# A chunked mLSTM recurrence: scores kept for a chunk's second visit, output transposes moved, numerator banks released one by one

## The diff under test

ScalarE copies the scores of a first visit from PSUM to SBUF (`keep_scores`, ahead of the exponentials of the same unit), and the second visit multiplies its decays with that copy; its score matmuls are gone. `turn(u-2)` stands at the end of `back(u)`, behind the state sums, where it stood between the two numerator products. VectorE signals `hs` after each of the three numerator banks, and TensorE waits bank by bank, with the heads in the order of the banks.

```diff
+        scores = at("scores", H_HI, [P, 8, 2, 4, CH])
+        first_of = {units[u][1]: x_index[u] for u in x_units if u not in second}
+        by_bank = ((0, 2, 4), (1, 3, 5), (6, 7))
 # TensorE
-                if n >= 2:
+                if n >= 2 and u not in sec_index:
                     i = x_index[u]
-                    done = sum(1 for v in second if v <= u - 4)
                     if i >= 1:
                         pe.wait_ge(sem("sd_ready"), i)
-                    if done:
-                        pe.wait_ge(sem("glo_ready"), done)
+                        pe.wait_ge(sem("scores_kept"), KEPT_BASE + i)
...
-                    if i >= 1:
-                        pe.wait_ge(sem("hs_ready"), i)
                     pe.wait_ge(sem("state_ready"), 4 * (u - 1))
-                    for h in range(HEADS):
-                        pair, par = h // 2, h % 2
-                        pe.matmul(num_of(h), dmat[:, i % 4, h, :], vch[:, v_slot[u], h, :],
-                                  start=(h in (0, 1, 6)), stop=False, skip_group_check=True)
-                    if u >= 2:
-                        turn(u - 2)
+                    for g, heads in enumerate(by_bank):
+                        if i >= 1:
+                            pe.wait_ge(sem("hs_ready"), 3 * (i - 1) + g + 1)
+                        for h in heads:
+                            pe.matmul(num_of(h), dmat[:, i % 4, h, :], vch[:, v_slot[u], h, :],
+                                      start=(h in (0, 1, 6)), stop=False, skip_group_check=True)
...
                 if u >= carried:
+                    turn(u - 2)
                     return
...
                 mm.then_inc(sem("unit_done"), 1)
+                turn(u - 2)
 # ScalarE
+            def keep_scores(u):
+                if u in x_index and u not in sec_index:
+                    if x_index[u] == 0:
+                        act.wait_ge(sem("vo_done"), len(evacs))
+                    act.wait_ge(sem("s_done"), x_index[u] + 1)
+                    act.activation(scores[:, units[u][1] - 2].rearrange("p par pair t -> p (par pair t)"), bank(0, 1024), ACT.Copy)\
+                        .then_inc(sem("scores_kept"), 1)
...
                 if u + 1 < len(units):
+                    keep_scores(u + 1)
                     decay(u + 1)
                 if u >= 2:
                     turned(u - 2)
 # VectorE
-                    dve.wait_ge(sem("s_done"), i + 1)
-                    dve.tensor_tensor(by_half(dmat[:, x_index[u] % 4]), by_half(dmat[:, x_index[u] % 4]),
-                                      bank(0, 1024).rearrange("p (par pair t) -> p par pair t", par=2, t=CH), ALU.mult).then_inc(sem("sd_ready"), 1)
+                    if u in sec_index:
+                        dve.wait_ge(sem("scores_kept"), KEPT_BASE + first_of[n] + 1)
+                        product = scores[:, n - 2]
+                    else:
+                        dve.wait_ge(sem("s_done"), i + 1)
+                        product = bank(0, 1024).rearrange("p (par pair t) -> p par pair t", par=2, t=CH)
+                    dve.tensor_tensor(by_half(dmat[:, x_index[u] % 4]), by_half(dmat[:, x_index[u] % 4]), product, ALU.mult).then_inc(sem("sd_ready"), 1)
...
-                        for h in range(HEADS):
-                            src = num[:, h % 2, h // 2, 0:P] if h < 6 else num2[:, h - 6, 0:P]
-                            ins = dve.scalar_tensor_tensor(hs[:, n - 2, P * h:P * h + P], src, dens[:, 2, h:h + 1],
-                                                           hs[:, n - 2, P * h:P * h + P], ALU.mult, ALU.add)
-                        ins.then_inc(sem("hs_ready"), 1)
+                        for heads in by_bank:
+                            for h in heads:
+                                src = num[:, h % 2, h // 2, 0:P] if h < 6 else num2[:, h - 6, 0:P]
+                                ins = dve.scalar_tensor_tensor(hs[:, n - 2, P * h:P * h + P], src, dens[:, 2, h:h + 1],
+                                                               hs[:, n - 2, P * h:P * h + P], ALU.mult, ALU.add)
+                            ins.then_inc(sem("hs_ready"), 1)
```

More of the change, by code:

```diff
@@ L160 @@
 MODM_BASE = 80
+KEPT_BASE = 80
 def build(nc, a):
@@ L592, in build @@
             "s3": (("pool_low", 14), ("pre_lo", lows["x_pre2b"] + 19))},
-            {"down_w_high": 8, "down_a_high": 16, "down_w_low": 16, "down_a_low": 16, "pool_value": 16, "dve_value": 16,
+            {"down_w_high": 8, "down_a_high": 16, "down_w_low": 16, "down_a_low": 16, "pool_value": 16, "dve_value": 48,
              "step_done": 8, "evicted": 8, "res_added": 8, "half_pair0": 192, "half_pair1": 192, "half_pair2": 192, "half_pair3": 192,
@@ L659, in in_use @@
                 got = [("vo_done", evac_of[t][-1] + 1)]
-                return got + ([("num_done", len(x_units)), ("hs_ready", len(x_units))] if t >= len(MSEQ) - 2 else [])
+                return got + ([("num_done", len(x_units)), ("hs_ready", 3 * len(x_units))] if t >= len(MSEQ) - 2 else [])
             return [("mo_part", 8 + 3 * (K - K_MOUT + 1))]
@@ L1806, in turn @@
                 pe.wait_ge(sem("gated"), i + 1)
-                pe.wait_ge(sem("sd_ready"), sum(1 for v in x_units if v <= u + 3))
                 if i >= 1:
                     pe.wait_ge(sem("glo_ready"), i)
+                else:
+                    pe.wait_ge(sem("sd_ready"), len(first_of))
+                    pe.wait_ge(sem("scores_kept"), KEPT_BASE + len(first_of))
                 for h in range(HEADS):
@@ L3718, in back @@
                     if i >= 1:
-                        dve.wait_ge(sem("hs_ready"), i)
+                        dve.wait_ge(sem("hs_ready"), 3 * i)
                     num = ps[:, 2:5:2, 0:387].rearrange("p b (j v) -> p b j v", v=P + 1)
@@ L3743, in back @@
                             dve.tensor_tensor(dst[:, b_:6:2, :], num[:, b_, :, 0:P],
-                                              dens[:, 2, b_:6:2].unsqueeze(2).broadcast_to([P, 3, P]), ALU.mult)
+                                              dens[:, 2, b_:6:2].unsqueeze(2).broadcast_to([P, 3, P]), ALU.mult).then_inc(sem("hs_ready"), 1)
                         dve.tensor_tensor(dst[:, 6:8, :], num2[:, :, 0:P], dens[:, 2, 6:8].unsqueeze(2).broadcast_to([P, 2, P]), ALU.mult)\
@@ L4054, in _ @@
                         i = sec_index[v]
-                        pool.wait_ge(sem("hs_ready"), x_index[v] + 1)
+                        pool.wait_ge(sem("hs_ready"), 3 * (x_index[v] + 1))
                         pool.wait_ge(sem(f"o_in{i % 2}"), 16 * (i // 2 + 1))
```

## The computation

```python
def step(carry, xs):
    C, n, m = carry
    ...
    C_new = a[..., None, None] * C + e[..., None, None] * cc
    ...
s = jnp.einsum('bhctk,bhcsk->bhcts', q, k) * d_w
num = jnp.einsum('bhcts,bhcsv->bhctv', s, v) + a_t[..., None] * jnp.einsum('bhctk,bhckv->bhctv', q, c_prev)
den = jnp.sum(s, axis=-1) + a_t * jnp.einsum('bhctk,bhck->bhct', q, n_prev)
h = num / jnp.maximum(jnp.abs(den), jnp.exp(-m_t))[..., None]
...
hs = h_f + flip(h_b)
return (jax.nn.sigmoid(o) * hs) @ w_out
```

## The kernel as it stood

| | |
|---|---|
| time, median of 3 | 2297.99 us |
| the profiled execution: its own time, its span | 2295.55 us, 2293.7 us |
| busy share of PE, DVE, ACT, POOL | 96%, 66%, 44%, 45% |
| starts of the decayed-score products (L1777), units 4 to 11 | 1381.10, 1387.49, 1393.82, 1400.14, 1406.47, 1412.79, 1419.12, 1425.44 |
| the same, units 12 to 19 | 1431.76, 1438.59, 1445.47, 1453.88, 1463.79, 1472.09, 1480.40, 1490.35 |
| PE busy 1387.40 to 1438.00 (first visits), granted clock | 50.12 of 50.60 us, 1.00 |
| PE busy 1472.00 to 1480.30 (a second visit), granted clock | 6.59 of 8.30 us, 1.00 |

### One profiled run, no edit

The page is one execution under the profiler, slowest core; times in us unless marked ns, Lnnn a source line. Parts: engine busy times, 40 slices in busy tenths (PEclk is TensorE's granted clock), DMA queues, the critical chain, the costliest instruction groups (busy, mean ns, idle before and its releaser), DMA issues.

```text
span 2293.7 us, 35558 instructions
## 1 busy us (share of the span) xinstructions
PE 2206.8 (96%) x13230; PEld 1836.1 (80%) x13230; DVE 1517.5 (66%) x1994; ACT 1008.7 (44%) x1633; POOL 1023.8 (45%) x612
## 2 busy tenths in 40 slices
PE   7989999999999999999999999789999999999997
PEld 5657788888888889998899998667778888888885
DVE  5477566677797835465654727744677777888886
ACT  4654344444444455553532324333554444444443
POOL 0037667777500046662211115530498777771002
PEclk9999999999999999999999999989999999999998
DMA  8764432222382466534332346712212222228352
GB/s 342 253 226 165 162 131 85 82 83 82 110 317 67 165 243 226 177 129 162 116 113 80 104 140 191 251 56 74 74 50 83 81 82 82 110 99 292 129 175 101
DMA packets 123635, 326.32 MB, mean 142 GB/s; under 512 B 11376, under 2 KB 40816, under 8 KB 111216
## 3 DMA queue, kind: packets, MB, share of 16 engines
q1 hardware_dynamic: 105936, 299.35, 37.8%
q10 hardware_dynamic: 17568, 25.17, 3.0%
HBM read 269.82 MB, written 54.66 MB: 141 GB/s over the span
## 4 chain that ended last, share of the span: by engine, by line
PE 88%; DVE 3%; ACT 3%; DMA 2%; POOL 2%; issue 2%; ACTq 0%; SPq 0%; DVEq 0%; POOLq 0%
PE ps L1449 11%; PE ps L1451 11%; PE ps L1450 11%; PE ps L1079 6%; PE ps L1578 6%; PE ps L1081 6%; PE ps L1080 6%; PE ps L1579 6%; PE ps L1580 6%; PE ps L1622 3%; PE ps L1624 3%; PE ps L1623 3%; PE ps L1777 2%; PE ps L1217 1%; PE ps L1353 1%
## 5 line engine op out<-in xcount | busy, mean ns | idle before, releaser
L3120 DVE SCALAR_TENSOR_TENSOR acc<-ps,fcv,acc 128x945 f32<-128x945 f32 (+2 forms) x320 | 391.1, 1222 | 83.0 <-ACT acc L2299 49.6
L3865 POOL TENSOR_TENSOR w_lo<-raw,w_hi 128x2048 fp32r<-128x2048 f32 x36 | 170.2, 4728 | 374.8 <-ACT w_hi L2080 260.3
L3924 POOL TENSOR_TENSOR p_s_lo<-p_s_val,p_s_hi 128x512 fp32r<-128x512 f32 x160 | 242.8, 1527 | 116.1 <-ACT p_s_hi L2243 115.8
L1578 PE MATMUL ps<-da_hi,dw_hi 128*128 128x512 f32 x560 | 218.9, 391 | 0.0
L1579 PE MATMUL ps<-da_hi,dw_lo 128*128 128x512 f32 x560 | 218.1, 389 | 0.0
L1580 PE MATMUL ps<-da_lo,dw_hi 128*128 128x512 f32 x560 | 217.9, 389 | 0.0
L1622 PE MATMUL ps<-w_hi,hx_hi 128*128 128x256 f32 x512 | 145.4, 284 | 3.0 <-ACT stage L2652 3.0
L1623 PE MATMUL ps<-w_lo,hx_hi 128*128 128x256 f32 x512 | 144.9, 283 | 0.0
L1624 PE MATMUL ps<-w_hi,hx_lo 128*128 128x256 f32 x512 | 144.9, 283 | 0.0
L1578 PEld LDWEIGHTS ps<-da_hi,dw_hi 128*128 128x128 f32 x560 | 105.1, 188 | 23.4 <-issue 1.6
L1580 PEld LDWEIGHTS ps<-da_lo,dw_hi 128*128 128x128 f32 x560 | 105.1, 188 | 22.2
(11 more groups left out here) (515 smaller groups left out, 6502.0 us busy)
## 6 DMA issues: line engine op xcount, KB each, us to landing
f_raw<-in_ffn_w SPq DMA_DIRECT2D x25, 1024.0 KB, 5.0
modw<-in_modw SPq DMA_DIRECT2D x48, 512.0 KB, 8.4
raw<-in_ffn_w SPq DMA_DIRECT2D x23, 1024.0 KB, 5.0
a_scr<-fprod SPq DMA_DIRECT2D x40, 512.0 KB, 2.6
land_w<-in_ffn_w SPq DMA_DIRECT2D x40, 512.0 KB, 4.1
f_raw_b<-in_ffn_w SPq DMA_DIRECT2D x18, 1024.0 KB, 5.0
land_b<-a_scr SPq DMA_DIRECT2D x30, 512.0 KB, 5.0
raw<-in_mlstm_w SPq DMA_DIRECT2D x14, 1024.0 KB, 5.2
```

The source lines that it names most:

```text
L1578: pe.matmul(out, dw_hi[r][:, ws], da_hi[r][:], start=begins, stop=False, skip_group_check=True)
L3120: dve.scalar_tensor_tensor(out, src, cv[:, t:t + 1], out, ALU.mult, ALU.add).then_inc(sem("tap_done"), 1)
L3924: pool.tensor_tensor(p_lo[p][:], src, p_hi[p][:].bitcast(F32), ALU.subtract).then_inc(S.sem("lo_in"), 1)
```

## Expected

TensorE (6.33 us a unit) bounds first visits, a ring (8.3 us) second visits. Terms 17 + 1 - 3 + 6 + 1 = 22 us, perhaps 5 more for the clock: 2325 us, 2312 to 2345 in 8 of 10 cases.

## Timing with the edit

The kernel now needs 1.9% more time.

The changed kernel takes 2341.0 us (median of 4, 2339.74 to 2341.45) against 2298.32 us before in the same series: ratio 1.0188, 95% interval 1.0176 to 1.0200. It is 42.7 us slower. The profiled execution took 2341.02 us with a span of 2339.2 us.

What follows compares the result with a forecast made beforehand.

Steps and rivals of the forecast that it cites:

- both mechanisms: First visits: exponentials, product and state update wait behind the score copy; second visits: moved transposes lengthen the path to normalising.
- the lower clock: TensorE idles more, so its clock falls earlier than the existing fall to 0.83 near the end: perhaps 5 us more.
- the second visits: From unit 14 on, transposes behind product and state sums: net 2 us for four units, 6 us; about 1 in last two.
- 17 us of waiting on the first visits: Units 4 to 10: state sums start about 6.0 us after the scores, before 3.6; 2.4 us a unit more, 17 us.
- Unit 4: First of the first visits that the late exponentials lengthen: about 1 us more.
- the ring: Second visits' bound: numerator products, transposes, ScalarE's copy, VectorE's low part and hs, 8.3 us; the change adds about 3.3.
- The gain of 3 us in units 11 to 13: Second visits where TensorE is the limit: dropped score matmuls (1.1 us) with bank-by-bank release save about 3 us.
- the forecast 1.3 for the released banks: Second visits from unit 14: release after three of eight heads of the 2.16 us normalising gives back 1.3 us.
- The other side: Exponentials and transposes stay off the path, nearly 2 us saved in each of eight second visits: 2284 us; chance faster 0.05.

## Review

### Why the prediction was right, and where its terms were off

The forecast was 2325 us, 27 us slower, with a range of 2312 to 2345; measured were 2341.0 us, 42.7 us slower. The direction and both mechanisms were right; two terms of the sum, the lower clock and the second visits, were much too small, and one gain did not come.

**Main cause: the place of the score copy.** ScalarE takes its work in order, and the copy, which must wait for the scores, was put ahead of the exponentials, which need not. The forecast was that exponentials, product and state update then follow the scores one after the other, 6.0 us up to the state sums, and that TensorE waits 2.4 us a unit. Measured: 5.8 us and 2.2 us, and 13.4 us for the six waits together. With the copy put behind the exponentials, so that VectorE's product waits for it, the kernel took 2315.65 us: 25.4 of the 42.7 us came back, units 4 to 11 fell from 67.8 to 44.9 us, and the copy still took its 1.02 us.

**The term that was sized too small: what the wait does to the clock.** The forecast put 17 us of waiting on the first visits and "perhaps 5" on an earlier fall of the clock over the whole recurrence. Units 4 to 11 grew by 23.5 us. Behind each wait of 2.2 us the state sums, key transposes and scores ran wholly or in part at the lower of the two levels (1.2 in place of 2.4 GHz): 1.79, 1.12 and 1.57 us in one visit where they took 1.10, 0.66 and 1.16. With twelve added transposes in that wait the granted clock rose from 0.84 to 1.00, a visit went from 10.18 to 8.53 us, and the kernel from 2341.0 to 2331.41 us. Units 4 to 11 fell by 8.2 us, from 67.8 to 59.6. So the clock took 8 to 10 us in the first visits alone, where the forecast allowed 5 for the whole recurrence. The Trainium skill ("TensorE: Matmul & The Clock Gate", section "Part 1: The HAM clock gate") states two levels, with the lower as the default that activity lifts. The trace agrees: a group of sixteen matmuls took 2.05 us at a granted clock of 1.00 and 3.78 us at 0.50.

**Unit 4.** For the first of these visits about 1 us was forecast; the stretch up to its product grew by 3.03. In the kernel before, ScalarE's table load for the exponentials (1.28 us, at 1374.66) ran while TensorE made the scores; now it stands between copy and exponentials, at 1379.14. TensorE idles 4.6 us in place of 2.2, and the product group behind it takes 3.81 us in place of 2.05. The copy behind the exponentials took 2.4 of these 3.0 us away.

**Second visits.** The transposes behind the state sums lengthen the ring through copy, low part and normalising, since VectorE takes the low part first. That was forecast, as 7 us; from unit 14 to the last normalising it was 16.65. With the transposes back between the two products the kernel took 2319.47 us, 21.5 us less, and that stretch 51.1 us in place of 71.2. With VectorE's low part put behind the normalising and the transposes left where the change has them, the stretch fell by 13.6 us against the same kernel without that edit. The ring was worked out at the full clock, but the granted clock was 0.76 there (0.94 before), and the product group took 3.49 to 3.78 us in the last four units where it takes 2.05 at the full clock. An estimate from the chain that ended last, adding up what its matmul groups took beyond their times at the full clock, gives about 10 us, against 3.3 us in the kernel before; so the clock is probably most of the 9.7 us that the forecast missed. In one visit a product of 3.00 us in place of 1.22 stood on that chain as well. No run kept TensorE busy in this stretch, so the clock's share is not shown by experiment.

**The gain of 3 us in units 11 to 13 that did not come** (0.43 us came). The score matmuls went as planned, but the product made during unit 12 took 2.46 us in place of 1.22 and TensorE then waited 1.16 us for the state, and unit 14 waited 1.75 us for its values. With copy and transposes both put back in place, one late visit does show the ring at 6.94 us in place of 8.30, close to the forecast 1.3 for the released banks. But that kernel took 2295.74 us, ratio 0.9992 (0.9981 to 1.0002): the four visits before it took 7.95 to 10.25 us, with late loads of gates and values in the first ones, a product of 3.20 us on the chain in the third and a product group of 3.78 us in the fourth. The other side, 2284 us if exponentials and transposes stayed off the path, was too hopeful for the same reasons.

### What to carry to other kernels

On an engine that works in order, a new instruction hands its own wait to all that stand behind it: put what waits for a late producer behind what could run ahead, and look at what else was running ahead by a unit. A transpose moved off one engine's path moves onto it again if the consumer's order on another engine is left as it was. A wait of 2.2 us in each 10 us visit cost 1.65 us more through the clock here, so a wait on TensorE should not be counted at its own length alone. A gain in a ring should be held against the next limits, here loads and GpSimd, before it is counted.

### What the hardware showed that was not expected

The product of decays and scores takes 1.22 us from PSUM in all eight first visits of the changed kernel. In the kernel before, the product from PSUM that starts at 1400.26 also took 1.22 us, although GpSimd was at work on a mask from 1399.85 to 1402.21:

```profile
1399.85 2.36 POOL L4048 TENSOR_TENSOR dmat<-dmat,masks 128x1024 f32<-128x1024 f32 x1 [3.73 <-DMA qa<-query_scr]
```

From the copy in SBUF it takes 1.22 us alone and up to 3.00 us beside GpSimd. Two places in the changed kernel's timeline (VectorE's product, GpSimd's gating and mask):

```profile
1486.00 2.35 POOL L4076 TENSOR_TENSOR hs<-hs,och 128x1024 f32<-128x1024 f32 x1 [2.39 <-DVE hs L3756]
...
1486.43 3.00 DVE L3729 TENSOR_TENSOR dmat<-dmat,scores 128x1024 f32<-128x1024 f32 x1
...
1488.31 3.33 POOL L4067 TENSOR_TENSOR dmat<-dmat,masks 128x1024 f32<-128x1024 f32 x1
```

```profile
1511.55 1.22 DVE L3729 TENSOR_TENSOR dmat<-dmat,scores 128x1024 f32<-128x1024 f32 x1
1511.71 3.27 POOL L4076 TENSOR_TENSOR hs<-hs,och 128x1024 f32<-128x1024 f32 x1 [5.11 <-DVE hs L3756]
```

Whichever starts second ends about its own time after the other has ended: the first product at 1489.43, 1.08 us behind the gating's end at 1488.35; the last gating at 1514.98, 2.21 us behind the product's end at 1512.77. The Trainium skill ("SBUF — State Buffer", section "Who interferes with whom") says that a VectorE instruction with two SBUF inputs and a GpSimd instruction that reads SBUF exclude each other, and that the order of issue decides who waits. The trace agrees. Keeping a tile in SBUF in place of PSUM thus costs VectorE up to 1.8 us where GpSimd is busy; in the changed kernel three of the eight second visits show it (2.46, 3.00 and 3.00 us). With copy and transposes both put back in place three visits show it too (2.63, 2.32 and 3.20 us), and all three products stand on the chain that ended last; this price of the kept scores may be part of why that kernel is no faster than the one before. What it took from the total was not measured by itself.
